# Sample attention: key groups spread between score steps and halves of the values, probabilities and values one round later, a seventh gather buffer

**Trace summary.** One profiled execution on the slowest core, in us unless ns is written; L12 is line 12 of the kernel. 1 busy time (PEld: TensorE's weight loads), 2 busy tenths in 40 slices (PEclk: granted clock), 3 DMA queues, 4 the chain that ended last, 5 costly groups with the idle time before them and its releaser, 6 DMA issues.

```text
span 1485.1 us, 29109 instructions
## 1 busy us (share of the span) xinstructions
PE 1415.5 (95%) x12732; PEld 1320.1 (89%) x12732; DVE 761.4 (51%) x1039; ACT 485.8 (33%) x750; POOL 541.7 (36%) x293
## 2 busy tenths in 40 slices
PE   5999969799999999998899999999999999999995
PEld 5788669799999999998899887677999999999995
DVE  5657765541522514568466655564564162351555
ACT  4212243321222212345465644442332121221232
POOL 3432203344433444333322354331344443444442
PEclk9999969999999999999999999999999999999998
DMA  9312109322222322332111276772223222222221
GB/s 218 86 30 58 59 0 66 108 86 86 86 90 94 99 85 85 129 102 85 54 33 33 60 304 245 260 282 73 61 88 100 94 86 85 85 85 85 85 86 60
DMA packets 132111, 148.25 MB, mean 100 GB/s; under 512 B 22768, under 2 KB 123248, under 8 KB 127792
## 3 DMA queue, kind: packets, MB, share of 16 engines
q1 hardware_dynamic: 124848, 104.90, 25.4%
q0 software_dynamic: 7168, 41.95, 7.6%
HBM read 142.81 MB, written 4.03 MB: 99 GB/s over the span
## 4 chain that ended last, share of the span: by engine, by line
PE 88%; DVE 5%; issue 3%; ACT 2%; POOL 1%; DMA 0%; DVEq 0%; SPq 0%; ACTq 0%; POOLq 0%
PE ps L1345 67%; PE ps L1571 5%; PE ps L1387 3%; PE ps L1612 3%; PE ps L1660 2%; POOL wl L474 1%; ACT wh L586 1%; PE ps L1407 1%; DVE xl L890 1%; DVE rstd L909 0%; PE ps L1395 0%; PE ps L1651 0%; PE ps L1507 0%; PE ps L1669 0%; PE ps L1641 0%
## 5 line engine op out<-in xcount | busy, mean ns | idle before, releaser
L474 POOL TENSOR_TENSOR wl<-raw,wh 128x1024 fp32r<-128x1024 f32 (+1 forms) x181 | 441.4, 2440 | 717.1 <-ACT wh L586 717.0
L586 ACT ACTIVATE wh<-raw 128x1024 fp32r<-128x1024 f32 (+1 forms) x181 | 189.3, 1046 | 650.3 <-PE ps L1345 619.5
L1345 PE MATMUL ps<-xh,wh 128*128 128x272 f32 x1472 | 308.5, 291 | 20.9 <-DVE xl L890 13.2
L1345 PE MATMUL ps<-xh,wl 128*128 128x272 f32 x1472 | 304.6, 289 | 0.0
L1345 PE MATMUL ps<-xl,wh 128*128 128x272 f32 x1472 | 304.2, 289 | 0.0
L1345 PE MATMUL ps<-mh,wh 128*128 128x272 f32 x1312 | 272.6, 289 | 6.9 <-POOL wl L474 3.1
L1345 PE MATMUL ps<-mh,wl 128*128 128x272 f32 x1312 | 272.0, 289 | 0.0
L1345 PE MATMUL ps<-ml,wh 128*128 128x272 f32 x1312 | 271.2, 288 | 0.0
L1345 PEld LDWEIGHTS ps<-xh,wh 128*128 128x128 f32 x1472 | 231.2, 190 | 31.8 <-POOL wl L474 20.1
L1345 PEld LDWEIGHTS ps<-xl,wh 128*128 128x128 f32 x1472 | 232.0, 189 | 0.0
L1345 PEld LDWEIGHTS ps<-xh,wl 128*128 128x128 f32 x1472 | 231.2, 190 | 0.0
(11 more groups left out here) (244 smaller groups left out, 1470.9 us busy)
## 6 DMA issues: line engine op xcount, KB each, us to landing
raw<-w_up SPq DMA_DIRECT2D x32, 1024.0 KB, 5.4
raw<-w_down SPq DMA_DIRECT2D x32, 1024.0 KB, 5.1
raw<-w_pw SPq DMA_DIRECT2D x16, 512.0 KB, 5.4
raw<-w_pw SPq DMA_DIRECT2D x4, 1024.0 KB, 5.6
raw<-w_o SPq DMA_DIRECT2D x4, 1024.0 KB, 5.1
raw<-w_dq SPq DMA_DIRECT2D x3, 1024.0 KB, 5.3
raw<-w_uq SPq DMA_DIRECT2D x4, 768.0 KB, 4.5
x<-xT SPq DMA_DIRECT2D x4, 544.0 KB, 7.3
```

The costliest lines, as they stand in the source:

```text
L474: pf.tensor_tensor(weight(wl, u), weight_raw(u), f32(weight(wh, u)), ALU.subtract).then_inc(w_lo, 1)
L586: af.activation(weight(wh, u), weight_raw(u), ACT.Copy).then_inc(w_hi, 1)
L1345: m = tf.matmul(ps[:, 2 * (u % 2) + bank, 0:width], w[:, k, :], a[:, k, part], start=(k == 0 and n == 0), stop=(k == nk - 1 and n == 2))
```

**Starting point.**

| | before |
|---|---|
| time, median of 3 (lowest to highest) | 1486.59 us (1485.45 to 1489.63) |
| the profiled execution's own time | 1486.94 us |
| its span in the profile | 1485.1 us |
| TensorE busy / weight loads busy | 1415.5 us (95%) / 1320.1 us (89%) |
| VectorE / ScalarE / GpSimd busy | 761.4 / 485.8 / 541.7 us |
| key transposes, latents (line 1571) | 64.9 us in 512 |
| DMA busy share, 863 to 898 us | 0.79, 296 GB/s |
| DMA busy share, 969 to 1004 us | 0.71, 265 GB/s |
| granted TensorE clock, 863 to 1030 us | 1.00 in each of five stretches |

**Computes.**

```python
def one(args):                       # for each of the 8 samples
    ql, qp, cn, kn, pages = args
    cp = cache_ckv[pages].reshape(-1, KV_LORA)       # 4096 x 256
    kp = cache_kpe[pages].reshape(-1, QK_ROPE_DIM)   # 4096 x 64
    s_past = (einsum('thl,pl->htp', ql, cp) + einsum('thr,pr->htp', qp, kp)) * ATTN_SCALE
    s_new = ...                                      # the 4 new tokens, causal
    p = softmax(concatenate([s_past, s_new], -1))
    return einsum('htp,pl->thl', p[..., :n_past], cp) + einsum('hts,sl->thl', p[..., n_past:], cn)
```

**Modification.** The ten groups of a round are turned in another order (`ORDER`), and their copies land accordingly. The scores become three steps (first half of the latents, second half, rotary part), with key groups between them; each step waits only for the copies that it needs. Probabilities are turned and values taken one round later, the values in two halves with two key groups between. The folds' result has one fixed bank. A seventh buffer is added, and the gathers from the fifth on start after the last head of the prompt. In the prompt's attention the samples' rotary step moves to the end of a head.

```diff
-CB = 6
+CB = 7
+ORDER = (0, 2, 1, 3, 4, 5, 7, 6, 8, 9)
...
# GpSimd
             pool.wait_ge(qa_mm, 1)
-            for j in range(2, CB):
-                gather(j)
+            gather(2)
+            gather(3)
...
             low(U_WO)
             low(U_WO + 1)
-            for i in range(NSC):
-                for j in (2 * i + CB, 2 * i + CB + 1):
-                    if j < NCH:
-                        gather(j)
+            pool.wait_ge(pv_mm, NH)
+            for j in range(4, NCH):
+                gather(j)
# ScalarE
             for i in range(NSC):
-                if i >= SPB and i % SPB == 0:
-                    weights_out(i // SPB - 1)
                 keys(i + 1, (0,))
+                if i > 0:
+                    if i % SPB == 0:
+                        weights_out(i // SPB - 1)
+                    probs_out(i - 1)
+                keys(i + 1, (2, 4))
                 act.wait_ge(ks_max, i + 1)
                 af.activation(ss[:, :], ps[:, 3 + i % 2, :], ACT.Exp, ...)
-                keys(i + 1, (2, 4))
-                act.wait_ge(kp_mm, i + 1)
-                af.activation(pts[:, :, :].rearrange("p a b -> p (a b)"), ps[:, 5, :], ACT.Copy).then_inc(kp_out, 1)
+                if i > SPB and i % SPB == 1:
+                    folded_out(i // SPB - 1)
                 keys(i + 1, (6, 8))
...
# VectorE, in the prompt's heads
                 pvh_()
                 df.tensor_tensor(ml[:, h, 0:NP], ps[:, 7, :], ...)
+                if h + 1 < NH and (h + 1) % 2 == 0:
+                    rotary_samples((h + 1) // 2)
# VectorE, in the rounds
             for i in range(NSC):
...
+                keys(i + 1, (1,))
                 dve.wait_ge(ks_mm, i + 1)
                 m = st[:, i % SETS, 0:1]
                 link(df.tensor_reduce(m, ps[:, 3 + i % 2, :], AX.X, ALU.max))
                 df.tensor_scalar(nmx[:, i % SETS:i % SETS + 1], m, ...)
-                keys(i + 1, (1, 3, 5, 7, 9))
...
+                keys(i + 1, (3, 5))
+                if i > 0:
+                    values_out(i - 1)
+                keys(i + 1, (7, 9))
# TensorE
-            def scores_s(i):
+            def scores_s(i, c):
                 b = i // SPB
-                pe.wait_ge(kt_act, 5 * (i + 1))
-                pe.wait_ge(kt_dve, 5 * (i + 1))
-                for c in range(3):
-                    for s in range(SETS):
+                pe.wait_ge(kt_act, 5 * i + (4, 5, 5)[c])
+                pe.wait_ge(kt_dve, 5 * i + (3, 4, 5)[c])
+                for s in range(SETS):
...
-            def values(i):
+            def values(i, part):
...
-                for q in range(SETS):
+                for q in range(2 * part, 2 * part + 2):
...
             for i in range(NSC):
-                scores_s(i)
-                keys(i + 1, range(6))
-                if i == NSC - 1:
-                    out_first(U_WO, range(6))
-                probs_turned(i)
-                keys(i + 1, range(6, 10))
-                if i >= SPB and i % SPB == 0:
-                    folded(i // SPB - 1)
-                if i == NSC - 1:
-                    out_first(U_WO, range(6, DC))
-                values(i)
+                if i > SPB and i % SPB == 0:
+                    pe.wait_ge(e_out, i // SPB - 1)
+                scores_s(i, 0)
+                keys(i + 1, (0,))
+                scores_s(i, 1)
+                if i > 0:
+                    probs_turned(i - 1)
+                else:
+                    values_new()
+                keys(i + 1, (1, 2))
+                if i > SPB and i % SPB == 1:
+                    folded(i // SPB - 1)
+                scores_s(i, 2)
+                keys(i + 1, (3, 4))
+                if i > 0:
+                    values(i - 1, 0)
+                keys(i + 1, (5, 6))
+                if i > 0:
+                    values(i - 1, 1)
+                keys(i + 1, (7, 8, 9))
...
```

More of the change, by code:

```diff
@@ L250, in decoder_program @@
         nat1, kp1 = sb("nat1", [P, RPC * KL], F32, smp_mem), sb("kp1", [P, RPC * ROPE], F32, smp_mem)
-        nat = sb("nat", [P, CB - 2, RPC * KL], F32, smp_mem)
-        kp = sb("kp", [P, CB - 2, RPC * ROPE], F32, smp_mem)
+        nat = sb("nat", [P, CB - 3, RPC * KL], F32, smp_mem)
+        kp = sb("kp", [P, CB - 3, RPC * ROPE], F32, smp_mem)
         kt = sb("kt", [P, 10, SK], F32, smp_mem)
+        nat6, kp6 = sb("nat6", [P, RPC * KL], F32, smp_mem), sb("kp6", [P, RPC * ROPE], F32, smp_mem)
         oc = sb("oc", [P, SETS, KL], F32, smp_mem)
@@ L321, in latents @@
         def latents(j):
-            return (nat0, nat1)[j % CB][:, :] if j % CB < 2 else nat[:, j % CB - 2, :]
+            m = j % CB
+            return nat[:, m - 2, :] if 2 <= m < CB - 1 else (nat0, nat1, nat6)[min(m, 2)][:, :]
         def rotaries(j):
-            return (kp0, kp1)[j % CB][:, :] if j % CB < 2 else kp[:, j % CB - 2, :]
+            m = j % CB
+            return kp[:, m - 2, :] if 2 <= m < CB - 1 else (kp0, kp1, kp6)[min(m, 2)][:, :]
         mask_new = con[:, CON["maskn"]:CON["maskn"] + 2 * NS].rearrange("p (a b) -> p a b", a=2)
@@ L346, in keys_at @@
             return ps[:, RING[n % 4], :]
-        def folded_at(b):
-            return ps[:, 3 + (b + 1) % 2, 0:KC * NS]
+        FOLDED = ps[:, 3, 0:KC * NS]
         POFF = [0, P, 3 * P, 6 * P]
@@ L777, in keys @@
                     act.wait_ge(kt_mm, 10 * i + g + 1)
-                    af.activation(kt[:, g, :], keys_at(10 * i + g), ACT.Copy).then_inc(kt_act, 1)
+                    af.activation(kt[:, ORDER[g], :], keys_at(10 * i + g), ACT.Copy).then_inc(kt_act, 1)
             def softmax():
@@ L830, in folded_out, with probs_out @@
                 af.activation(os_[:, :, :, NT * b:NT * b + NT].rearrange("p c h t -> p (c h) t"),
-                              folded_at(2 * b + 2).rearrange("p (a t) -> p a t", t=NT), ACT.Copy).then_inc(e_out, 1)
+                              FOLDED.rearrange("p (a t) -> p a t", t=NT), ACT.Copy).then_inc(e_out, 1)
+            def probs_out(i):
+                act.wait_ge(kp_mm, i + 1)
+                af.activation(pts[:, :, :].rearrange("p a b -> p (a b)"), ps[:, 5, :], ACT.Copy).then_inc(kp_out, 1)
             act.wait_ge(n_max, 2)
@@ L847, in _ @@
                               accum_out=st[:, i % SETS, 1:2]).then_inc(ks_exp, 1)
-                keys(i + 1, (2, 4))
-                act.wait_ge(kp_mm, i + 1)
-                af.activation(pts[:, :, :].rearrange("p a b -> p (a b)"), ps[:, 5, :], ACT.Copy).then_inc(kp_out, 1)
+                if i > SPB and i % SPB == 1:
+                    folded_out(i // SPB - 1)
                 keys(i + 1, (6, 8))
-                if i >= SPB and i % SPB == 0:
-                    folded_out(i // SPB - 1)
+            probs_out(NSC - 1)
             weights_out(NB - 1)
@@ L1172, in rotary_split, with rotary_samples @@
                 df.tensor_tensor(xl[0:64, QC, 0:NP], t0[64:P, 0:NP], f32(xl[64:P, QC, 0:NP]), ALU.subtract).then_inc(lo, 1)
+            def rotary_samples(n):
                 df.tensor_tensor(t0[:, NP:T], t0[:, NP:T], RS, ALU.mult).then_inc(rq_out, 1)
@@ L1198, in keys @@
                     dve.wait_ge(kt_mm, 10 * i + g + 1)
-                    df.tensor_copy(kt[:, g, :], keys_at(10 * i + g)).then_inc(kt_dve, 1)
+                    df.tensor_copy(kt[:, ORDER[g], :], keys_at(10 * i + g)).then_inc(kt_dve, 1)
             def prob(i):
@@ L1221, in _ @@
             rotary_split(0)
+            rotary_samples(0)
             for h in range(NH):
@@ L1286, in _ @@
             for i in range(NSC):
[L1287 to L1292, removed]
+                if i > 0 and i % SPB == 0:
+                    collect(i // SPB - 1)
                     weights(i // SPB - 1)
+                if i > SPB and i % SPB == 1:
                     folds(i // SPB - 1)
+                keys(i + 1, (1,))
                 dve.wait_ge(ks_mm, i + 1)
@@ L1298, in _ @@
                 df.tensor_scalar(nmx[:, i % SETS:i % SETS + 1], m, -SCALE, None, ALU.mult).then_inc(ks_max, 1)
-                keys(i + 1, (1, 3, 5, 7, 9))
-                if i % SPB == SPB - 1:
-                    collect(i // SPB)
+                if i == 0:
+                    dve.wait_ge(ko_mm, 1)
+                    df.tensor_copy(onew[:, :, :].rearrange("p a b -> p (a b)"), ps[:, 6, :]).then_inc(ko_out, 1)
+                keys(i + 1, (3, 5))
+                if i > 0:
+                    values_out(i - 1)
+                keys(i + 1, (7, 9))
+            collect(NB - 1)
             weights(NB - 1)
@@ L1560, in keys @@
                     return
-                for g in groups:
+                for o in groups:
+                    g = ORDER[o]
                     j, k = 2 * i + g // 5, g % 5
@@ L1564, in keys @@
                         pe.wait_ge(c_in[j % CB], 32 * (j // CB + 1))
-                    n = 10 * i + g
+                    n = 10 * i + o
                     if n >= 4:
@@ L1602, in _ @@
                 outputs(h)
-            def scores_s(i):
+            def scores_s(i, c):
```

(48 more changed lines are left out.)

**Predicted.** TensorE's own work was taken to bound the samples' stage, its time depending on the order. 1486.6 us before, plus 15.6 for switches, minus 2.6 given back, made about 1499 us, range 1489 to 1507.

**After the run.** Run time went up by 1.4%.

The changed kernel took 1510.07 us (1509.04 to 1512.61) against 1489.88 us before (1485.45 to 1491.22, more runs than ahead of the prediction). The ratio is 1.0145, 95% interval 1.0127 to 1.0163: slower by 1.3 to 1.6%. The profiled execution took 1509.64 us with a span of 1507.8 us, 22.7 us over the span before.

What follows compares the result with a forecast made beforehand.

Steps and rivals of the forecast that it cites:

- the one that was named: Samples' rounds on TensorE: each switch between 128-wide transposes and 32-wide matmuls costs about 0.13 us, ten a round instead of two.
- Eight more borders a round at 0.13 us, 15.6 us over some 15 rounds: Samples' rounds: 8 x 0.13 = 1.0 us a round more on TensorE, 15.6 us over some 15 rounds.
- Later probabilities, values and gathers leave the rounds alone: Samples' rounds: gathers keep their slack though values come free a round later; tight, can add a little.
- roughly 8.5 us: Slack left for gathers by the seventh buffer and a need late in the round, against 5.9 us to land.
- 2 to 3 us given back by the prompt's rotary step and fewer waits behind the folds: Prompt's heads lose the sample rotary step from their path, folds lose small copy waits (0.1 to 0.2 us, seven rounds).
- the sum: Whole kernel: 1486.6 + 15.6 - 2.6 = about 1499 us, range 1489 to 1507.
- The strongest way to the other side: Samples' rounds: extras are copy waits, not switches; spreading groups removes 0.27 us a round, ending at 1482; faster 0.12.

**Why the prediction had the direction and missed the size.**

The main cause of the loss is the one that was named: the change turns two borders a round between 128-wide transposes and 32-wide matmuls into ten, and each costs 0.13 to 0.15 us of TensorE, the engine that sets the time of this stage. A plain round (half a sample) went from 9.39 to 10.54 us, and the kernel from 1489.9 to 1510.1 us. With scores and values put back into whole pieces and all else of the change left in, a round took 9.68 us and the kernel 1492.7 us beside 1486.3 before (0.45% slower, in place of 1.45%); with the scores alone cut in the old kernel, four borders cost 0.62 us a round. The Trainium skill, "TensorEngine Tiling (Array Packing)", section "Key Properties", says that a change of the tiling mode (of how the array is divided) drains TensorE. The traces fit this, with 0.13 to 0.15 us a change, and the weight loads idle 0.17 us going into the 32-wide matmuls and up to 0.84 us coming out of them. That a drain is what the time goes into, no run shows.

Point by point:

- Eight more borders a round at 0.13 us, 15.6 us over some 15 rounds: right. From the scores of round 1 to those of round 15 the time went from 141.1 to 155.2 us, 14.0 more, and one fold of 1.3 us has moved out of these fourteen rounds; like with like that is 1.1 us a round.
- Later probabilities, values and gathers leave the rounds alone: right. With the pieces put back whole the round is 0.29 us over the old one, the price of the two borders it still has more, and nothing is left for them. The gathers, for which roughly 8.5 us were forecast, were as tight as feared but hurt little: with 48 waits taken out of the changed kernel one of them landed 9.1 us after its buffer came free and held TensorE for 0.7 us; in the changed kernel itself none did.
- 2 to 3 us given back by the prompt's rotary step and fewer waits behind the folds: under-sized. The rotary step alone, moved in the old kernel, gave 4.2 us: at its old place it took 1.72 us and held the low keys three times, at the new one it takes 0.18 us.
- The samples' stage as a whole grew by 19.4 us, not 15.6: the term was sized for the rounds and left out the ends of the stage. Probabilities and values that come a round later leave round 0 (2.3 us) and are added behind round 15. Round 0 did not get shorter by that, since it has borders too and the chain leaves TensorE there for about 2 us (VectorE's maxima, then the copy of the new tokens' values, then a key copy). The end got longer by it, and by the moved fold of 1.3 us. And behind the folds at the end, 18 matmuls took 3.78 us, where the kernel with whole pieces had 2.36, because the granted clock fell to 0.50 there.
- The step that failed is the sum (in the prediction 1486.6 + 15.6 - 2.6, which is 1499.6 and was written as about 1499). It summed the touched stages alone and put everything behind them at no change, without a reason. The second MLP and what follows it became 7.6 us longer (438.5 to 446.0 us). The change adds 48 wait instructions to TensorE's program ahead of the MLP's loop, and at the loop's two returns TensorE stood still for 5.2 us in all, up to 1.9 us at a time: the branch back took 3.84 and 3.73 us, where it had taken 0.21, with 14 code fetches in 150 us against 1. Behind the first return the granted clock was 0.67. With 48 redundant waits taken out, so that the loop lay where it had lain, the fetches fell to 2 and the branches to 0.21 us, the part took 439.4 us, and the kernel 1498.7 us beside 1486.3 before (0.9% slower, in place of 1.45%). Without this term the trace sums to 15.1 us more than before, inside the forecast range; with it, to 22.7.

The Trainium skill, "Runtime: NRT & Kernel Launch", section "Instruction fetch mechanics", says that a taken branch whose target is not in the current window of two pages forces a fetch before the engine goes on. The trace agrees at the loop's new place, where the branch took 3.84 us. At the old place it does not: the branch goes back over 1,578 instructions, and the same loop returned twice, each time in 0.21 us and with one fetch in 150 us, so there the measurement decides. By the page's blocks of 256 instructions, the loop's 1,578 on TensorE cover seven or eight blocks according to where they start. That is an estimate from the page; no run here shows where a block begins.

The strongest way to the other side, that the extras at the borders were waits for copies, fell when the scores alone were cut in the old kernel: spreading the groups made the round 1.0 us longer, 0.62 of it at the four new borders.

**What to carry to other kernels.**

Where TensorE runs without a break, filling its gaps is worth nothing and the order of its work is priced by the changes between tile shapes: count them per round and keep work of one shape together. An edit to straight code moves every loop behind it in the instruction stream, so compare untouched stages between the two traces too; a loop that becomes longer with a busy instruction queue is such a case, and here 48 redundant waits left out put it back. A bundle can hide a gain: here the small moved step alone made the kernel 4.2 us faster (0.28%).

**What the runs showed of the hardware.**

A loop of 1,536 matmuls and weight loads returned with 1 or 2 code fetches in 150 us at one place and with 14 or 15 at a place 48 instructions on, its branch back taking 0.21 us at the one and 3.6 to 4.1 us at the other, at a price of 6.6 to 7.6 us for two returns and what stands behind them. All six programs fall into these two groups.

TensorE's clock also fell where it had work. Behind 32 matmuls of 32 columns at full clock, the next matmuls ran at half, the lower of the two levels of 1.2 and 2.4 GHz. Two windows of the kernel after; behind each window stand its length, the busy us and count of TensorE, its weight loads, VectorE, ScalarE and GpSimd, then the granted clock, and the DMA share and GB/s:

```profile
1047.50:1051.00 3.50, 3.50 (x34) 3.50 (x32) 0.00 (x0) 0.00 (x0) 0.00 (x0) 1.00 0.02 5
1051.00:1054.20 3.20, 3.20 (x15) 3.20 (x15) 0.42 (x1) 0.39 (x1) 0.00 (x0) 0.50 0.00 0
```

It fell in the same place in the kernel with only the prompt's part (33 matmuls in 5.77 us against 4.24 in the kernel before) and in the one with 48 waits less, and not in the other three, so this term of some 1.5 us comes and goes between kernels of nearly the same code. With one trace of each, whether it goes with the kernel or with the execution stays open.
